# Last block's third weight through other buffers, and the final sums on TensorE

### What is the reference?

```
def run_block(args):                      # one block of rows, one expert
    xb, e = args
    return (jax.nn.silu(xb @ w1[e]) * (xb @ w3[e])) @ w2[e]
...
# each token takes two experts, with gates
out = jnp.zeros((t, d), h.dtype).at[tok_sorted].add(y * gate)
...
x = x + g2 * hier_moe(h2, ...)            # residual
return rms_norm(x, final_gain)
```

### What does the change do?

The last block's w2 is loaded into slot 0, as soon as the low part of the last w1 is made there, and its high and low parts are made in slot 0 ahead of the last `hidden`; the last down-product reads slot 0. The load of the residual rows waits for that low part alone. The rows of the last block but one leave through a buffer of their own. In the final stage ScalarE makes eight 128x128 diagonal matrices of the first gate; TensorE sums, in float32, identity times residual rows and the diagonal times the first expert's rows in four pairs of PSUM banks; VectorE adds the gated second expert's rows from PSUM in two halves. ScalarE's scaling pass and one of VectorE's two adding passes over each tile go. The loops over extra blocks are written shifted by one block, with fewer conditions.

```diff
@@ buffers @@
+        yb_before_last = xr[0]
+        gate_diag = xr[1].rearrange("p (i t) -> p i t", i=NT)
+        SUMS = [(PJ0, PJ1), (T0, T1), (SC2, OB), (SC0, SC1)]
@@ sync engine @@
-            weights(2, n_extra + NE - 1, e_last)
+            weights(0, n_extra + NE, e_last, matrix=2)
             sp.wait_ge(x1_out, 16 * NT)
-            for n in range(3):
-                sp.wait_ge(lo_made[n], 2 * n_extra + 2 * NE)
+            sp.wait_ge(lo_made[0], 2 * n_extra + 2 * NE + 2)
             sp.dma_start(fx, x1_dram.rearrange("(i p) n -> p i n", p=P)).then_inc(fx_in, 16)
@@ tensor @@
-            def down(b, first=False):
+            def down(b, first=False, slot=2):
                 pe.wait_ge(hidT_ev, b + 1)
-                pe.wait_ge(lo_made[2], 2 * b + 2)
+                pe.wait_ge(lo_made[slot], 2 * b + 2 if slot else 2 * b + 4)
                 if not first:
                     pe.wait_ge(dn_ev, b)
...
-            down(n_extra + NE - 1)
+            up(n_extra + NE - 1)
+            down(n_extra + NE - 2)
+            hidden_transposes(n_extra + NE - 1)
+            down(n_extra + NE - 1, slot=0)
             pe.nop().then_inc(experts_left, 1)
+            def add_rows(i):
+                if i == 0:
+                    pe.wait_ge(fx_in, 16)
+                if i == 3:
+                    pe.wait_ge(experts_left, 3)
+                if i >= 4:
+                    pe.wait_ge(x2_made, i - 3)
+                for hf in range(2):
+                    mm(SUMS[i % 4][hf][:, :], ident[:, :], fx[:, i, hf * HALF:(hf + 1) * HALF], start=True, stop=False)
+            def add_first(i):
+                if i == 0:
+                    pe.wait_ge(gate_diag_made, 1)
+                pe.wait_ge(rows_in[i], 48)
+                for hf in range(2):
+                    last = mm(SUMS[i % 4][hf][:, :], gate_diag[:, i, :], fy1[i][:, hf * HALF:(hf + 1) * HALF],
+                              start=False, stop=True)
+                last.then_inc(acc_mm, 1)
+            for i in range(4):
+                add_rows(i)
+            add_first(0)
+            for i in range(1, NT):
+                add_first(i)
+                if i + 3 < NT:
+                    add_rows(i + 3)
@@ scalar @@
+            high(0, n_extra + NE)
+            silu(n_extra + NE - 1)
+            hidden_high(n_extra + NE - 1)
+            act.wait_ge(dn_ev, n_extra + NE - 1)
+            act.dma_start(y_dram[bass.ts(n_extra + NE - 2, P), :], yb_before_last).then_inc(y_last_out, 16)
             act.wait_ge(dn_ev, n_extra + NE)
             act.dma_start(y_dram[bass.ts(n_extra + NE - 1, P), :], yb_last).then_inc(y_last_out, 16)
...
             act.nop().then_inc(experts_left, 1)
+            for i in range(NT):
+                last = f(gate_diag[:, i, :], ident[:, :], ACT.Copy, scale=gt1[:, i:i + 1])
+            last.then_inc(gate_diag_made, 1)
...
-            def scale_rows(i):
-                act.wait_ge(rows_in[i], 48)
-                f(fy1[i], fy1[i], ACT.Copy, scale=gt1[:, i:i + 1]).then_inc(y1_scaled, 1)
@@ vector @@
+            low(0, n_extra + NE)
+            hidden(n_extra + NE - 1)
+            hidden_low(n_extra + NE - 1)
+            dve.wait_ge(dn_mm, n_extra + NE - 1)
+            tt(yb_before_last[:, 0:HALF], SC0[:, :], g2b[:, 0:HALF], ALU.mult)
+            tt(yb_before_last[:, HALF:D], SC1[:, :], g2b[:, HALF:D], ALU.mult).then_inc(dn_ev, 1)
             dve.wait_ge(dn_mm, n_extra + NE)
...
             def combine(i):
-                dve.wait_ge(y1_scaled, i + 1)
-                link(stt(fy1[i], fy2[i], gt2[:, i:i + 1], fy1[i], ALU.mult, ALU.add))
-                tt(fy1[i], fy1[i], fx[:, i, :], ALU.add).then_inc(x2_made, 1)
+                dve.wait_ge(acc_mm, i + 1)
+                for hf in range(2):
+                    cols = slice(hf * HALF, (hf + 1) * HALF)
+                    last = stt(fy1[i][:, cols], fy2[i][:, cols], gt2[:, i:i + 1], SUMS[i % 4][hf][:, :], ALU.mult, ALU.add)
+                last.then_inc(x2_made, 1)
```

More of the change, by code:

```diff
@@ L406, in trunk @@
         rows_in = [sem("rows_in%d" % i) for i in range(NT)]
-        y1_scaled = sem("y1_scaled")
+        gate_diag_made = sem("gate_diag_made")
+        acc_mm = sem("acc_mm")
         fx_in = sem("fx_in")
@@ L518, in tile_out, with weights @@
                 sp.dma_start(xn2_dram[i * P:(i + 1) * P, :], xn2[i % 2]).then_inc(xn2_out[i % 2], 16)
-            def weights(n, b, e, first=False):
-                k = KT if n < 2 else FKT
-                src = (w1, w3, w2)[n][0, e, :, :].rearrange("(p k) n -> p k n", k=k)
+            def weights(n, b, e, first=False, matrix=None):
+                matrix = n if matrix is None else matrix
+                k = KT if matrix < 2 else FKT
+                src = (w1, w3, w2)[matrix][0, e, :, :].rearrange("(p k) n -> p k n", k=k)
                 dst = raw[:, n, :].rearrange("p (k n) -> p k n", k=k)
@@ L939, in down @@
                 for hf in range(2):
-                    last = split_product((SC0, SC1)[hf], h_hi, h_lo, 2, slice(hf * HALF, (hf + 1) * HALF), FKT, D)
+                    last = split_product((SC0, SC1)[hf], h_hi, h_lo, slot, slice(hf * HALF, (hf + 1) * HALF), FKT, D)
                 last.then_inc(w_used[2], 1)
@@ L964, in _ @@
             n_extra = pe.value_load(nxi[0:1, 0:1], min_val=0, max_val=MAXEXTRA)
[L965 to L969, removed]
             with pe.Fori(0, MAXEXTRA // 4) as quad:
@@ L976, in _ @@
                             with pe.If(n_extra > j):
[L977 to L982, removed]
-            down(n_extra + NE - 1)
-            pe.nop().then_inc(experts_left, 1)
+                                up(j + NE - 1)
+                                row_transposes(j + NE, q + NE // 2, par)
+                                down(j + NE - 2)
+                                hidden_transposes(j + NE - 1)
+            up(n_extra + NE - 1)
+            down(n_extra + NE - 2)
+            hidden_transposes(n_extra + NE - 1)
+            down(n_extra + NE - 1, slot=0)
+            pe.nop().then_inc(experts_left, 1)
+            def add_rows(i):
[22 more added lines that the diff above has]
+                    add_rows(i + 3)
         @block.scalar
@@ L1262, in _ @@
             n_extra = act.value_load(nxi[0:1, 0:1], min_val=0, max_val=MAXEXTRA)
[L1263 to L1271, removed]
             with act.Fori(0, MAXEXTRA // 4) as quad:
@@ L1277, in _ @@
                             j = 2 * q + par
-                            with act.If(n_extra > j + 1):
-                                high(0, j + 1 + NE)
                             with act.If(n_extra > j):
[L1281 to L1288, removed]
+                                high(0, j + NE)
+                                silu(j + NE - 1)
+                                rows_high(j + NE)
+                                high(1, j + NE)
+                                hidden_high(j + NE - 1)
+                                high(2, j + NE - 1)
+                                store(j + NE - 2, par)
+            high(0, n_extra + NE)
[3 more added lines that the diff above has]
+            act.dma_start(y_dram[bass.ts(n_extra + NE - 2, P), :], yb_before_last).then_inc(y_last_out, 16)
             act.wait_ge(dn_ev, n_extra + NE)
@@ L1292, in _ @@
             for par in range(2):
-                n_par = act.value_load(nxi[0:1, 2 - par:3 - par], min_val=0, max_val=MAXEXTRA // 2)
-                act.wait_ge(y_out[par], 16 * n_par + 16 * (NE // 2 - par))
+                n_par = act.value_load(nxi[0:1, 1 + par:2 + par], min_val=0, max_val=MAXEXTRA // 2)
+                act.wait_ge(y_out[par], 16 * n_par + 16 * (NE // 2 - 1))
                 f(tail_mark[:, par:par + 1], eps[:, :], ACT.Copy)
-            act.wait_ge(y_last_out, 16)
+            act.wait_ge(y_last_out, 32)
             act.nop().then_inc(experts_left, 1)
+            for i in range(NT):
+                last = f(gate_diag[:, i, :], ident[:, :], ACT.Copy, scale=gt1[:, i:i + 1])
+            last.then_inc(gate_diag_made, 1)
             def store_out(i):
@@ L1311, in rms @@
                 f(frs[:, i:i + 1], fss[:, i:i + 1], ACT.Sqrt, bias=eps[:, :], scale=1.0 / D).then_inc(rms_made, 1)
-            for i in range(NT + 2):
+            for i in range(NT + 1):
                 if i < NT:
[L1315 to L1319, removed]
+                    rms(i)
+                if i:
+                    store_out(i - 1)
         @block.vector
@@ L1777, in _ @@
             n_extra = dve.value_load(nxi[0:1, 0:1], min_val=0, max_val=MAXEXTRA)
[L1779 to L1790, removed]
             with dve.Fori(0, MAXEXTRA // 4) as quad:
@@ L1797, in _ @@
                             with dve.If(n_extra > j):
[L1798 to L1804, removed]
+                                hidden(j + NE - 1)
+                                low(0, j + NE)
+                                rows_low(j + NE)
+                                low(1, j + NE)
```

(11 more changed lines are left out.)

### What did one profiled run look like?

One profiled execution on the slowest core, in us unless ns is written; L12 is line 12 of the kernel. 1 busy time (PEld: TensorE's weight loads), 2 busy tenths in 40 slices (PEclk: granted clock), 3 DMA queues, 4 the chain that ended last, 5 costly groups with the idle time before them and its releaser, 6 DMA issues.

```text
span 1300.7 us, 15717 instructions
## 1 busy us (share of the span) xinstructions
PE 1124.1 (86%) x5468; PEld 937.8 (72%) x5468; DVE 950.5 (73%) x1239; ACT 843.5 (65%) x1103; POOL 204.8 (16%) x158
## 2 busy tenths in 40 slices
PE   0599999999898999725999999999999999999920
PEld 0489777778776878724888888888888888888820
DVE  5664465552666566682899999999999999999728
ACT  2522556688931224505888888888888888888616
POOL 1020000000000000001223322333223332231022
PEclk9999989899998899757999999999999999999965
DMA  9672101003173553612899999999999999999667
GB/s 347 202 195 66 66 1 66 1 2 130 65 259 118 206 210 146 246 61 98 315 390 396 396 388 388 385 387 400 392 381 386 385 387 385 375 390 369 252 244 305
DMA packets 77583, 330.92 MB, mean 254 GB/s; under 512 B 13522, under 2 KB 14050, under 8 KB 50660
## 3 DMA queue, kind: packets, MB, share of 16 engines
q1 hardware_dynamic: 59732, 278.41, 56.4%
q0 software_dynamic: 10608, 29.37, 6.8%
q10 hardware_dynamic: 7200, 22.58, 4.3%
HBM read 300.97 MB, written 39.32 MB: 262 GB/s over the span
## 4 chain that ended last, share of the span: by engine, by line
PE 58%; DVE 26%; ACT 8%; issue 4%; DMA 3%; ACTq 0%; POOL 0%; DVEq 0%; POOLq 0%
PE PJ L915 30%; PE PJ L729 15%; DVE expert_weights_low L1539 12%; DVE rows_T_low L1733 3%; PE PJ L707 3%; ACT silu L1217 2%; DVE ada_sums L1349 1%; PE SC L698 1%; DVE mix_gain_rows L1349 1%; PE SC L915 1%; PE OB L819 1%; DMA mixer_work<-in_w_ada 1%; PE SC L753 1%; DVE combine_tiles L1822 1%; ACT L995 1%
## 5 line engine op out<-in xcount | busy, mean ns | idle before, releaser
L1539 DVE TENSOR_TENSOR expert_weights_low<-expert_weights,expert_weights_high 128x2048 fp32r<-128x2048 f32 x210 | 470.9, 2283 | 11.1 <-ACT expert_weights_high L1199 11.1
L1199 ACT ACTIVATE expert_weights_high<-expert_weights 128x2048 fp32r<-128x2048 f32 x210 | 389.8, 1906 | 47.8 <-DVE expert_out L1747 33.9
L915 PE MATMUL PJ<-expert_weights_high,rows_T_high 128*128 128x512 f32 x560 | 223.6, 399 | 15.8 <-DVE rows_T_low L1733 15.6
L915 PE MATMUL PJ<-expert_weights_low,rows_T_high 128*128 128x512 f32 x560 | 220.0, 393 | 0.0
L915 PE MATMUL PJ<-expert_weights_high,rows_T_low 128*128 128x512 f32 x560 | 219.6, 392 | 0.0
L915 PEld LDWEIGHTS PJ<-expert_weights_high,rows_T_high 128*128 128x128 f32 x560 | 106.1, 190 | 43.7 <-issue 12.1
L1207 ACT ACTIVATE rows_T<-T,sh,a 128x128 f32<-128x128 f32 x280 | 101.4, 467 | 39.2 <-PE T L907 39.2
L915 PEld LDWEIGHTS PJ<-expert_weights_high,rows_T_low 128*128 128x128 f32 x560 | 106.1, 190 | 22.5
L915 PEld LDWEIGHTS PJ<-expert_weights_low,rows_T_high 128*128 128x128 f32 x560 | 106.2, 190 | 21.0
L915 PE MATMUL SC<-expert_weights_high,hidden_T_high 128*128 128x512 f32 x280 | 113.2, 404 | 7.0 <-DVE expert_weights_low L1539 7.0
L915 PE MATMUL SC<-expert_weights_high,hidden_T_low 128*128 128x512 f32 x280 | 110.5, 395 | 0.0
(11 more groups left out here) (299 smaller groups left out, 1896.5 us busy)
## 6 DMA issues: line engine op xcount, KB each, us to landing
expert_weights<-in_w SPq DMA_DIRECT2D x210, 1024.0 KB, 7.5
expert_out_scratch<-expert_out ACTq DMA_DIRECT2D x34, 512.0 KB, 7.9
mixer_work<-in_w_ada SPq DMA_DIRECT2D x8, 2048.0 KB, 9.2
expert_out_scratch<-zeros POOLq DMA_DIRECT2D x4, 2048.0 KB, 15.6
even_weights<-in_w_in SPq DMA_DIRECT2D x6, 1024.0 KB, 7.2
mixer_rows<-in_w_ada SPq DMA_DIRECT2D x2, 2048.0 KB, 18.4
odd_weights<-in_w_in SPq DMA_DIRECT2D x4, 1024.0 KB, 10.7
mixer_rows<-in_x POOLq DMA_DIRECT2D x8, 512.0 KB, 4.3
```

What stands on the lines that cost most here:

```text
L915: last = mm(acc[:, :], lhs[:, k, :], rhs[:, k, cols], start=(k == 0 and m == 0), stop=(k == k_tiles - 1 and m == 2))
L1199: f(w_hi[:, n, half], raw[:, n, half], ACT.Copy).then_inc(hi_made[n], 1)
L1539: tt(w_lo[:, n, half], raw[:, n, half], w_hi[:, n, half].bitcast(F32), ALU.subtract).then_inc(lo_made[n], 1)
```

### How fast was the old version?

| What | Value |
| --- | --- |
| Median of 3 executions | 1303.35 us (1303.0 to 1306.29) |
| The profiled execution | 1302.46 us |
| Its span | 1300.7 us |
| PE busy | 1124.1 us (86%) |
| DVE busy | 950.5 us (73%) |
| ACT busy | 843.5 us (65%) |
| Load of a weight (L529), half a matrix x2 to a call | 210 issues, 1024 KB, 7.5 us to landing |
| Load of the residual rows (`combine_tiles<-x_scratch`) | one issue, 4096 KB, 13.2 us to landing |

### Faster or slower?

The changed kernel took 1297.38 us (median of 7, 1291.82 to 1301.66) against 1303.35 us (median of 7, 1302.68 to 1306.86) in the same comparison: 6.0 us less. Timed once more on another occasion the change gave 1295.57 us against 1303.71 us, ratio 0.9926 (0.9903 to 0.995). The profiled execution took 1294.33 us, with a span of 1292.2 us against 1300.7 us.

The account below looks back on a forecast made before the run. Only the last 65 us change, with TensorE's float32 products bounding the final tiles: their end near 1281.7 plus 7.6 us gives a 1289.3 us span, 11.4 less (about 6 earlier start, 5 faster tiles). Predicted 1292 us, range 1287 to 1297.5.

Parts of the forecast that it names:

- one of the two gains: Final tiles: faster tiles were to give about 5 of the 11.4 us, beside about 6 from the earlier start.
- TensorE's 7.0 us wait shrinks to 2.6 us: Ahead of the last down-product: it starts at about 1239.0 instead of 1243.4, after SC0 and SC1 are emptied, 4.4 us gained.
- The down-product's 8.28 us stay, since the clock falls in the wait: Last down-product: still 8.28 us, as the clock began falling by 1238.5 and needs some 5 us of work to return.
- The last store shrinks by 1.8 us because the residual rows' load is over: Last store before the gathers: its 4.73 us shrink by about 1.8 us, no longer beside the residual load started 9 us earlier.
- The gathers start 6.2 us earlier: Start of the final stage: the gathers of the experts' rows begin about 6.2 us earlier.
- TensorE needs 3.4 us for a tile, VectorE 2.8: Final tiles: four float32 products of 0.86 us take TensorE 3.4 us per tile; VectorE needs 2.8 us, before 3.86.
- the 2.5 us set down for a fallen clock: Final tiles: 2.5 us added to 20.6 us for about 24 products, because the clock has fallen in the wait.
- TensorE then sets the end, at 1281.7, and the faster tiles give 5 us: Final tiles: TensorE's products end near 1281.7, 7.6 us more follow; faster tiles give about 5 us.
- Strongest way to the other side: TensorE at half clock throughout: Final tiles: TensorE stays at half clock, 24 products take 41 us, time 1309 us; chance of slower 0.03.

Follow-up runs that it names:

- first part alone: Kernel before with the last w2 through slot 0, residual rows loaded early and reshaped loops, final tiles combined as before: 1300.37 us against 1303.71 us, ratio 0.9967.

### Why was the prediction right in its direction and too large in its size?

The main cause of the measured outcome, 6.0 us less (1303.35 to 1297.38 us), is that the last down-product starts and ends earlier, so that the gathers of the experts' rows start about 6.8 us earlier behind the last hidden_T_high pass (15.0 us in place of 21.8). That pass is ScalarE's last one in the expert blocks, and the stretches here are counted from it. With the last w2 in the other slot and the final tiles combined as before, the stretch from that pass to the end of the span fell from 64.3 to 57.8 us; with the sums on TensorE alone it fell to 63.0 us, and the timer showed no difference for them (ratio 0.9987, 0.9964 to 1.001). With both it was 56.5 and 55.5 us in two traces. The timer agrees on which part works, but not on its share: the slot alone gave 3.3 us where both parts gave 8.1, and this gap is open.

The forecast was 1292 us with a range up to 1297.5. The measured median lies inside it by 0.1 us, while medians of the same change differed by 1.8 us between two occasions. That it came to lie inside is luck as much as merit: one of the two gains was forecast at 5 us and gave 1 to 2.

- "TensorE's 7.0 us wait shrinks to 2.6 us": right. The wait was 7.01 us and became 2.70 us, and what now ends it is VectorE's emptying of the PSUM banks, as forecast.
- "The down-product's 8.28 us stay, since the clock falls in the wait": wrong. It took 5.71, 5.72 and 5.74 us in two traces of the changed kernel and one of its first part alone, at a granted clock of 1.00, that is 2.4 GHz. In the kernel before, the clock averaged 0.76 in the microsecond from 1238 to 1239, and TensorE had ended at 1236.4; with the change it stood at 1.00 from 1236 to 1247, also over the 2.7 us without a product. This gave 2.6 us that were not counted. By the Trainium skill, "TensorE: Matmul & The Clock Gate", part 1, the throttled clock is the default and activity releases it; the kernel before agrees: its last down-product started at 0.50 after 7 us of idleness, and the clock came back to 1.00 at about 1248.7.
- "The last store shrinks by 1.8 us because the residual rows' load is over": wrong. The store took 4.82 us (4.73 before). The residual load started at 1233.99 in place of 1243.41, but the store started 7.6 us earlier too, and the load took 15.1 us in place of 13.2. It landed at 1249.1, so the two ran beside each other for 3.6 us, as before (3.5). So this term was 0, and that offset most of the gain at the clock.
- "The gathers start 6.2 us earlier": right in sum (7.5 us earlier in the trace, of which 0.7 lay ahead of the last hidden_T_high), by two errors that nearly cancelled: 2.6 us at the clock not counted, 1.8 us at the store counted in vain.
- "TensorE needs 3.4 us for a tile, VectorE 2.8": right as durations. A product takes 0.86 us at full clock, and the pairs of products come 3.43 us apart in the middle tiles. That the first gated products started at 1258.51, where 1258.5 was forecast, is chance: they followed the early residual products without a wait, and it was these that started at half clock. The gated products themselves ran at full clock up to 1280, so the 2.5 us set down for a fallen clock did not come there.
- "TensorE then sets the end, at 1281.7, and the faster tiles give 5 us": this is the step that failed. The waiting on gathers was left out of the sum. TensorE ended at 1284.7, with 2.7 us of waits for gathers among its last two tiles, and from the first gather to the end of the span it is 41.6 us in the first trace and 40.5 in the second, from 42.5: 1 to 2 us gained in place of 5. The table splits this stretch (us):

| Stretch | Before | Change, first trace | Change, second trace |
| --- | --- | --- | --- |
| first gather to the landing of the last | 30.0 | 30.4 | 30.9 |
| from there to VectorE's first pass over the last tile | 3.9 | 3.7 | 2.1 |
| from there to the end of the span | 8.7 | 7.5 | 7.5 |

From the first gather to the landing of the last it is some 30 us whoever consumes them (29.1 to 30.9 us in all seven traces with all the stores). In the kernel before, the last two took 9.5 and 10.3 us to land (the last issued at 1277.85, so landed by 1288.1), and VectorE came to the last tile only at 1292.04, so that this cost nothing. With the change nothing queues at VectorE any more, but TensorE's products for the last tile now stand between the landing and VectorE, and they take back 2.0 to 3.6 of the 3.9 us.

The last gather takes 11.0 us because output stores are in flight beside it: four were issued from 1268.96 to 1279.25, while it ran from 1270.05 to 1281.06. With seven of the eight stores left out no gather took over 7.2 us and the stretch from the last hidden_T_high pass to the end became 53.8 us; with half of TensorE's products left out it stayed at 57.0 us. The first shows the transfers as the bound, the second that TensorE's amount of work is not. The Trainium skill, "DMA: Bandwidth & Descriptors", section "Issuing engines are not separate DMA queues", says that transfers started by different engines run on the same 16 DMA engines and interleave; the trace agrees: the longest of the gathers issued by GpSimd took 11.0 us beside the stores issued from ScalarE, and 7.2 us without them.

- Not in the sum: after a wait of 2.07 us for the last gather the last tile's four instructions took 3.59 us in the first trace, at a granted clock of 0.50 from 1282 to 1284; after a wait of 2.05 us they took 2.00 us in the second, at 1.00. These 1.6 us are more than the whole difference of 1.0 us between the two traces' stretches.
- The loops written anew were taken to cost nothing; they cost 0.6 us at the entry to the extra blocks, once (8.20 to 8.23 us between two VectorE passes in six traces, 7.59 in the two with the old loops).
- "Strongest way to the other side: TensorE at half clock throughout": did not come. The clock stood at 1.00 from 1256 to 1280, and half clock took its 1.6 us only in the last tile, in one of the two traces. Products added to shorten the waits ahead of the final tiles gave nothing (ratio 0.9944 against 0.9926 without them).

The landing times of the last two gathers of the kernel before, and VectorE's pass of its last tile in the timeline:

```profile
DMA to landing us min/median/max: 9.5/9.9/10.3
```

```profile
1292.04 1.28 DVE L1816 SCALAR_TENSOR_TENSOR combine_tiles<-combine_tiles,gate_second 128x1024 f32<-128x1024 f32 x1
```

The windows of the changed kernel (length, then PE, PEld, DVE, ACT and POOL busy, PEclk, DMA share, GB/s) show both readings, the full transfers and the clock that stays up until the last tile:

```profile
1236.00:1243.00 7.00, 4.68 (x21) 3.92 (x22) 1.89 (x3) 0.26 (x1) 0.00 (x0) 1.00 0.98 359
1243.00:1247.00 4.00, 1.01 (x5) 0.51 (x3) 1.29 (x2) 0.20 (x1) 0.00 (x0) 1.00 1.02 418
...
1268.00:1272.00 4.00, 4.00 (x11) 1.79 (x10) 3.35 (x5) 2.03 (x5) 2.39 (x3) 1.00 1.03 418
1272.00:1276.00 4.00, 4.00 (x11) 1.63 (x9) 3.11 (x5) 1.88 (x6) 0.00 (x0) 1.00 1.02 414
1276.00:1280.00 4.00, 2.36 (x5) 0.68 (x4) 3.55 (x6) 1.44 (x3) 0.00 (x0) 1.00 0.92 378
1280.00:1284.00 4.00, 2.90 (x4) 0.97 (x4) 1.89 (x3) 1.44 (x3) 0.00 (x0) 0.67 0.65 269
```

The DMA share is at 1.0 both where the residual load meets the stores (1236 to 1247) and from 1268 to 1276, two stretches whose work I had taken to be free to move.

What stays open: the source of the scatter ahead of 500 us was not sought; in the eight traces it is up to 4.4 us, against a gain of 6.0, and the intervals are as wide as they are because of it. The share of each part by the timer stays open too, and so does why the clock fell in some waits and not in others of the same length. With TensorE's waits filled the last store took 6.10 us in place of 4.82, and with the sums alone 6.29 in place of 4.73; why is not known.

### What carries over to other kernels?

When a compute engine is relieved in a stage that also streams, look up for the last transfer of that stage its issue, its time to landing and how long its consumer left it lying: here it lay about 4 us. Then count what stands behind that landing in the new kernel. Here TensorE's products for the last tile took 2.0 to 3.6 us of those 4 back, and so little was left of a forecast gain of 5 us. A load that is started earlier can meet the same transfer again if that one moves too; write down what it now runs beside. And where executions scatter by more than the effect, compare traces from a common row just ahead of the change, not by their whole spans.

### What did the hardware show that was not expected?

Idle stretches of the same length had both outcomes for TensorE's clock. Before, it stood at 1.00 until 1238.5, 2.1 us after TensorE's last product, and at 0.50 from 1239. With the change it stood at 1.00 across a wait of 2.70 us; the down-product took 5.71 to 5.74 us in all five traces with the new slot and unfilled waits. Ahead of the last tile a wait of 2.07 us ended in products at 0.50 in one trace, and a wait of 2.05 us in products at 1.00 in another.

Gathers of 512 KB slow down towards the end of a train when stores run beside them: from 4.6 us for the fastest to 11.0 us for the last, against 7.2 us at most without those stores. And the same 4096 KB load beside the same 512 KB store took 13.2 us in one execution and 15.4 in one execution of another kernel that issues the same work up to there.
